# The output projection of four tiles as three one-pass products, and the last sums divided between TensorE and VectorE

## The edit

Tile 0 of the projection stays in fp32. For tiles 1 to 4 ScalarE rounds `w_out` and the tile's inputs to fp32r, VectorE and GpSimd subtract the rounded part (the rest of `w_out` is written over it), and each product becomes three products of parts. The rounded weights stand in slots 0 and 3, so the two late modulation slices move ahead of the projection, and their two bias products into tile 0; small products of the identity (`clock`, `clock_on`) take the old places. All four weight slots are released by the projection's last tile. The gather of results has one DMA for each tile in place of two. TensorE adds the residual and the two rows of tiles 0 and 2 as products with the identity into PSUM, for tiles 1 and 3 the residual and a sum that VectorE has made, and of tile 4 the first half; VectorE adds the second. The norm reads PSUM, every tile has an output buffer of its own, and the last store is split in two.

```diff
+DVE_SUMS = (1, 3)
...
+        def out_part(name, slot):
+
+            whole = over_it(name, KT * SL, slot3 - 4 * SLOT * (RING - 1 - slot))
+            return whole[:, :].rearrange("p (k n) -> p k n", k=KT)
+
+        out_hi = [out_part(f"out_hi{half}", (0, 3)[half]) for half in range(2)]
+        out_lo = [out_part(f"out_lo{half}", (1, 2)[half]) for half in range(2)]
...
+        y_hi = [r.rearrange("p (k n) -> p k n", k=KT) for r in (ab_r[:, KT * TOK + 7168:KT * TOK + 8192], cd_r[:, 1536:2560])]
+        yret_lo = ab_r[:, 0:2560].rearrange("p (t m n) -> p t m n", t=NT, m=CB)
+        yconv_lo = cd_r[:, CB * TOK:2 * CB * TOK].rearrange("p (m t) -> p m t", m=CB)
...
+        out_high_done = lambda half, c: (4, 10)[half] - 3 + c
+        y_high_done = lambda t, group: (5, 11, 13, 15)[t - 1] + group
+        out_low_done = lambda half: (1, 5)[half]
+        y_low_done = lambda t: (3, 7, 9, 11)[t - 1]
...
+        def sum_bank(t, half):
+
+            return bank[(2 * t + half) % 8]
...
+        def out_low_part(eng, half, c):
+
+            two = slice(2 * c, 2 * c + 2)
+            return eng.tensor_tensor(out_lo[half][:, two, :], wide(ADA_ALL + N_IN + half)[:, two, :], out_hi[half][:, two, :],
+                                     ALU.subtract)
...
+            if item == FIRST_EXPERT_ITEM:
+                eng.wait_ge(wout_mm, 2 * NT - 1 + (slot in (2, 3)))
+            elif slot == 3 and len(before) == 1:
...
+            both_rows = y_rows.rearrange("(j t p) n -> t p j n", j=2, t=NT)
             for t in range(NT):
-                for j in range(2):
-                    sp.dma_start(got[:, t, j, :], y_rows[j * TOK + P * t:j * TOK + P * t + P, :]).then_inc(got_in[t], 16)
+                sp.dma_start(got[:, t, :, :], both_rows[t]).then_inc(got_in[t], 16)
 
             for t in range(NT):
-                sp.wait_ge(out_ready, t + 1)
                 dst = y_prompt[0] if t == 0 else y_sample[0, P * (t - 1):P * t, :]
-                sp.dma_start(dst, outb[:, t % 2, :]).then_inc(stored[t % 2], 16)
-            sp.wait_ge(stored[0], 16 * 3)
-            sp.wait_ge(stored[1], 16 * 2)
+                if t < NT - 1:
+                    sp.wait_ge(out_ready, 2 * t + 2)
+                    sp.dma_start(dst, outb[:, t, :]).then_inc(stored, 16)
+                    continue
+                for half in range(2):
+                    cols = slice(SL * half, SL * half + SL)
+                    sp.wait_ge(out_ready, 2 * t + half + 1)
+                    sp.dma_start(dst[:, cols], outb[:, t, cols]).then_inc(stored, 16)
+            sp.wait_ge(stored, 16 * (NT + 1))
...
+            def y_low(t):
+
+                for group in range(2):
+                    pool.wait_ge(high_act, y_high_done(t, group))
+                    whole, low = y_part(t, group)
+                    pool.tensor_tensor(low, whole, y_hi[(t - 1) % 2][:, CB * group:CB * group + CB, :],
+                                       ALU.subtract).then_inc(low_pool, 1)
+
+            pool.wait_ge(high_act, out_high_done(0, 3))
+            pool.wait_ge(wout_mm, 1)
+            out_low_part(pool, 0, 3).then_inc(low_pool, 1)
+            y_low(1)
+            pool.wait_ge(high_act, out_high_done(1, 3))
+            pool.wait_ge(wout_mm, 2)
+            for c in (2, 3):
+                out_low_part(pool, 1, c).then_inc(low_pool, 1)
+            y_low(2)
+            pool.wait_ge(mod_out[3], 16)
+            rows_back(3)
             for t in range(NT):
-                if t == 2:
-                    pool.wait_ge(scale2_ready, 1)
+                if t in (1, 2):
+                    y_low(t + 2)
...
             gather_rows(0, idx[:, 1:2])
-            pool.wait_ge(mod_out[3], 16)
-            rows_back(3)
             pool.wait_ge(xe_mm, 2)
...
+            late_mod_sum(0)
             mod_row(MOD_TURNS[-1][-1])
 
+            def out_high(half):
+
+                landed(act, ADA_ALL + N_IN + half)
+                act.wait_ge(mod_mm, LATE_MODS[half] + 1)
+                for c in range(4):
+                    two = slice(2 * c, 2 * c + 2)
+                    act.activation(out_hi[half][:, two, :], wide(ADA_ALL + N_IN + half)[:, two, :], ACT.Copy).then_inc(high_act, 1)
+
+            def y_high(t):
+
+                if t == 1:
+                    act.wait_ge(modrow_mm, ADA_ALL - ADA_FIRST)
+                elif t == 2:
+                    act.wait_ge(scale2_ready, 1)
+                else:
+                    act.wait_ge(wout_mm, 2 * (t - 2) + 2)
+                for group in range(2):
+                    act.activation(y_hi[(t - 1) % 2][:, CB * group:CB * group + CB, :], y_part(t, group)[0],
+                                   ACT.Copy).then_inc(high_act, 1)
+
+            late_mod_sum(1)
+            out_high(0)
+            late_mod_row(0)
+            late_mod_row(1)
+            act.wait_ge(modrow_ev, ADA_ALL - ADA_FIRST)
+            act.dma_start(mod_rows[3].rearrange("s (h n) -> s h n", h=2), late_row[96:98, :, :]).then_inc(mod_out[3], 16)
+            y_high(1)
+            out_high(1)
+            y_high(2)
+
             for t in range(NT):
+                if t in (1, 2):
+                    y_high(t + 2)
...
+            act.activation(hstat[:, 1, :], hstat[:, 0, :], ACT.Sqrt)
+            act.wait_ge(y_all, 1)
             for t in range(NT):
-                if t == 0:
-                    act.wait_ge(y_all, 1)
-                act.wait_ge(x2_ready, t + 1)
                 if t >= 1:
-                    act.wait_ge(ssq3_done, t)
-                act.activation(sq7, x[:, t, :], ACT.Square, accum_out=stat[:, 0, t:t + 1]).then_inc(ssq3_done, 1)
+                    act.wait_ge(ssq3_done, 2 * t)
+                for half in ((1, 0) if t == NT - 1 else (0, 1)):
+                    if t == NT - 1 and half == 1:
+                        act.wait_ge(x2_dve, 4)
+                        src = x[:, t, SL:D]
+                    else:
+                        act.wait_ge(x2_mm, 2 * t + half + 1)
+                        src = sum_bank(t, half)[:, :]
+                    act.activation(sq7[:, SL * half:SL * half + SL], src, ACT.Square, scale=1.0 / 32.0,
+                                   accum_out=stat[:, 3 * half, t:t + 1]).then_inc(ssq3_done, 1)
...
+            def late_mod(n):
+
+                s = LATE_MODS[n]
+                landed(pe, N_IN + s)
+                w = wide(N_IN + s)
+                for kt in range(KT):
+                    j = kt % 4
+                    last = pe.matmul(bank[2 + n][32 * j:32 * j + 32, :], cs[:, kt, :], w[:, kt, :],
+                                     start=(kt < 4), stop=(kt >= 4))
+                last.then_inc(mod_mm, 1)
+
+            def late_mod_row(n):
+
+                pe.wait_ge(mod_ev, LATE_MODS[n] + 1)
+                if n == 0:
+                    pe.wait_ge(modrow_ev, len(ROW_MODS))
+                    pe.wait_ge(mod_ev, LATE_MODS[0])
+                    pe.wait_ge(b_late_in, 16 * 2)
+                pe.matmul(bank[7 - n][96:98, :], k("sel_rows")[0:SUM_ROWS + 1, 0:2], late_sum[n][0:SUM_ROWS + 1, :],
+                          start=True, stop=True).then_inc(modrow_mm, 1)
+
...
+                else:
+                    late_mod(0)
...
+            late_mod(1)
...
+                if n == 2:
+                    pe.wait_ge(mod_ev, ADA_ALL)
+                if t == 1:
+                    pe.wait_ge(high_act, out_high_done(half, 3))
+                    pe.wait_ge(low_dve, (3, 5)[half])
+                    pe.wait_ge(low_pool, out_low_done(half))
+                if t >= 1 and half == 0:
+                    pe.wait_ge(high_act, y_high_done(t, 1))
+                    pe.wait_ge(low_pool, y_low_done(t))
                 w = wide(ADA_ALL + N_IN + half)
                 for kt in steps:
+                    if t >= 1:
+                        low = y_part(t, kt // CB)[1][:, kt % CB, :]
+                        last = split_product(bank[n % 4][:, :], (y_hi[(t - 1) % 2][:, kt, :], low),
+                                             (out_hi[half][:, kt, :], out_lo[half][:, kt, :]), kt == 0, kt == KT - 1)
+                        continue
...
                 project(t, 0)
+                if t == 0:
+                    late_mod_row(0)
+                    late_mod_row(1)
...
+            def clock_on(turns):
+
+                for _ in range(turns):
+                    pe.matmul(bank[3][:, 0:P], ident, ident, start=True, stop=True)
...
-            late_mod(0)
-            late_mod(1)
+            clock(14)
             router_T(NT - 1)
             clock(2)
             router(NT - 1)
             slots(NT - 2)
             picked_rows(NT - 2)
-            late_mod_row(0)
-            late_mod_row(1)
+            clock_on(5)
             ranks(NT - 1)
...
+            def sum_rows(t, rows_, first, last_, halves=(0, 1)):
+
+                for half in halves:
+                    for n, r in enumerate(rows_):
```

(145 more changed lines are left out.)

## The computation

```
out = jnp.concatenate([y_conv, y_ret], axis=-1) @ w_out
x = x + g1 * m                                   # residual after the mixer
xn = rmsnorm(x, norm_ffn_g) * (1 + sc2) + sh2    # second norm
x = x + g2 * hier_moe(xn, ...)                   # sum over a token's two experts
y = rmsnorm(x, final_norm_g)
```

## Where the time went without the edit

| what | before |
|---|---|
| median of three runs | 674.67 us |
| the profiled execution's own time | 675.08 us |
| its span | 673.3 us |
| TensorE busy | 588.2 us, 87% |
| VectorE busy | 307.8 us, 46% |
| ScalarE rounding one 128x1024 piece (L804) | 1062 ns |
| GpSimd subtracting one 128x1024 piece (L638) | 2452 ns |
| GB/s in slices 20 to 24 of 40 (336.7 to 420.8 us) | 127, 67, 338, 414, 353 |
| granted TensorE clock in the last two slices | 0.5, 0.5 |

### One profiled run, no edit

The page is one execution under the profiler, slowest core; times in us unless marked ns, Lnnn a source line. Parts: engine busy times, 40 slices in busy tenths (PEclk is TensorE's granted clock), DMA queues, the critical chain, the costliest instruction groups (busy, mean ns, idle before and its releaser), DMA issues.

```text
span 673.3 us, 8667 instructions
## 1 busy us (share of the span) xinstructions
PE 588.2 (87%) x3540; PEld 403.5 (60%) x3540; DVE 307.8 (46%) x627; ACT 140.8 (21%) x270; POOL 137.8 (20%) x113
## 2 busy tenths in 40 slices
PE   3799999999999989989999999999998887778600
PEld 3579999988888865644555586555554444444200
DVE  1432118706330545715366844554553655333446
ACT  5325431122313143320211221111010000000012
POOL 0042734343342200020000103122221112111100
PEclk9989999999999999989999988999998889999955
DMA  7986240330303369687631899999999999999984
GB/s 278 386 297 221 66 144 1 126 113 12 126 1 124 106 227 393 246 329 301 241 127 67 338 414 353 417 418 418 419 416 419 420 417 418 421 419 419 375 313 172
DMA packets 50315, 183.81 MB, mean 273 GB/s; under 512 B 5924, under 2 KB 6100, under 8 KB 38880
## 3 DMA queue, kind: packets, MB, share of 16 engines
q1 hardware_dynamic: 42092, 161.59, 61.3%
q0 software_dynamic: 7216, 18.99, 7.8%
q10 hardware_dynamic: 964, 2.63, 1.1%
HBM read 172.79 MB, written 16.81 MB: 282 GB/s over the span
## 4 chain that ended last, share of the span: by engine, by line
PE 70%; DMA 15%; SPq 6%; DVE 5%; ACT 2%; issue 1%; POOLq 0%; DVEq 0%; ACTq 0%
PE bank L1046 10%; PE bank L1047 10%; PE bank L1374 9%; PE bank L1220 9%; PE bank L1048 9%; DMA ring<-in_w_up_e 8%; PE bank L1394 4%; DMA arena_ab<-in_w_up_e 4%; PE bank L1005 3%; PE bank L1317 2%; SPq L483 2%; PE bank L1022 2%; SPq L482 2%; PE bank L1366 1%; PE bank L1100 1%; SPq L491 1%
## 5 line engine op out<-in xcount | busy, mean ns | idle before, releaser
L1374 PE MATMUL bank<-ring,arena_ab 128*64 128x256 f32 x352 | 83.3, 392 | 12.1 <-DMA ring<-in_w_up_e 11.7
L638 POOL TENSOR_TENSOR w_lo<-ring,w_hi 128x1024 fp32r<-128x1024 f32 x25 | 61.3, 2452 | 112.6 <-ACT w_hi L804 112.6
L1378 PE MATMUL bank<-ring,arena_ab 128*64 128x256 f32 x352 | 83.4, 392 | 0.0
L1374 PEld LDWEIGHTS bank<-ring,arena_ab 128*64 128x64 f32 x352 | 48.8, 141 | 49.6 <-DMA ring<-in_w_up_e 20.4
L1478 DVE TENSOR_TENSOR arena_ab<-arena_ab,bank 64x256 f32<-64x256 f32 x32 | 19.5, 610 | 114.0 <-ACT arena_ab L960 114.0
L1046 PE MATMUL bank<-xn_hi,w_hi 128*128 128x320 f32 x192 | 62.1, 323 | 3.1 <-DVE xn_lo L1478 2.9
L1046 PE MATMUL bank<-w_hi,xn_hi 128*128 128x512 f32 x160 | 63.3, 396 | 0.0
L1047 PE MATMUL bank<-w_lo,xn_hi 128*128 128x512 f32 x160 | 62.9, 393 | 0.0
L1048 PE MATMUL bank<-w_hi,xn_lo 128*128 128x512 f32 x160 | 62.8, 393 | 0.0
L1047 PE MATMUL bank<-xn_lo,w_hi 128*128 128x320 f32 x192 | 59.9, 312 | 0.0
L1048 PE MATMUL bank<-xn_hi,w_lo 128*128 128x320 f32 x192 | 59.7, 311 | 0.0
(11 more groups left out here) (254 smaller groups left out, 968.6 us busy)
## 6 DMA issues: line engine op xcount, KB each, us to landing
ring<-in_w_ada SPq DMA_DIRECT2D x11, 2048.0 KB, 12.8
ring<-in_w_down_e SPq DMA_DIRECT2D x22, 1024.0 KB, 25.6
ring<-in_w_gate_e SPq DMA_DIRECT2D x22, 1024.0 KB, 23.2
ring<-in_w_up_e SPq DMA_DIRECT2D x22, 1024.0 KB, 26.1
ring<-in_w_in SPq DMA_DIRECT2D x6, 2048.0 KB, 7.8
arena_ab<-in_w_down_e SPq DMA_DIRECT2D x15, 512.0 KB, 23.8
x<-in_w_gate_e SPq DMA_DIRECT2D x5, 1024.0 KB, 25.0
arena_ab<-in_w_gate_e SPq DMA_DIRECT2D x5, 1024.0 KB, 24.8
```

The lines of the kernel that those rows point to most:

```text
L638: pool.tensor_tensor(as_piece(w_lo[p_ % 2], p_), piece_of(w, p_), as_piece(w_hi[p_ % 2], p_), ALU.subtract).then_inc(w_lo_ready, 1)
L1374: pe.matmul(bank[2 + p_][0:BLK, 0:DE], lhs, w_gate(s)[:, kt, :], start=(kt == 0), stop=(kt == KT - 1))
L1378: last = pe.matmul(bank[2 + p_][BLK:2 * BLK, 0:DE], lhs, w_up(s)[:, kt, :], start=(kt == 0), stop=(kt == KT - 1))
```

## Measured

The kernel now needs 0.74% less time.

The changed kernel took 668.8 us (median of four runs, 668.57 to 670.74) against 674.16 us before (now the median of four runs, 673.26 to 674.99); the ratio is 0.9926, with a 95% interval from 0.9907 to 0.9944. That is 5.4 us, less than half of the 12.5 us forecast. The profiled execution of the change is the longest of its four (670.74 us, span 669.1 us against 673.3 us), so between the two traces there are 4.2 us.

A forecast was written before the change was run, and what follows sets the result against it. TensorE and VectorE were taken to bound the middle, then transfers the expert loop. Projection 6 us earlier and filler 1.5 us made transfers about 7.5 us earlier; with the tail's 5 us, 12.5 us in all: 662 us, range 655 to 670.

The forecast's parts named there:

- the splitting of the weights: Start of the projection: rounding and subtracting just hide behind tile 0, with 0.5 us allowed.
- The shorter products: Projection after tile 0: a half tile takes 5.5 us in place of 6.96 us; 9.7 us stay on the path.
- The late modulation: Partly moved ahead of or inside tile 0; with the two bias products it costs about 3 us.
- its bias products: Two products, 2.38 us before, now ahead of or inside tile 0; part of the cost of about 3 us.
- The filler: After the projection, in the old places: shorter than what moved away, 1.5 us more gained.
- The transfers: Expert loop: weights wait for the projection, so the transfers follow it and end about 7.5 us earlier.
- The tail: After the gather: TensorE adds and no tile waits for a store; last scaling about 5 us earlier relative to the gather.
- The way to a slower kernel that was named: Weight split stalls TensorE 6 us and the tail's products run at half clock: 677 us; chance of slower 0.08.
- the tail's products at half clock: After the gather: 15 products take 26 us in place of 13 us, some 8 us more than VectorE took.

The follow-up runs named there:

- the projection's part alone: The changed kernel with the sums, gathers and output buffers of the kernel before: 675.51 us, ratio 1.0009.
- the tail's part alone: The kernel before with only the change's sums on TensorE and VectorE, one gather and one output buffer per tile: 670.63 us, ratio 0.9930.

## Review

### Why the prediction was wrong

The kernel was forecast at 662 us and took 668.8 us. The step that failed is the splitting of the weights (ScalarE rounds them, VectorE and GpSimd subtract the rounded part, which leaves the rest): it was said to hide behind tile 0 for 0.5 us, and it cost TensorE 8.5 us, which is the whole gain of the projection. From the start of tile 1 to the end of the last tile's first half the kernel took 58.1 us, before and after. The forecast took GpSimd's 2.45 us from the input projection, gave VectorE's subtractions no duration, and overlooked that the change sets VectorE and GpSimd to subtract at the same time.

- **The main cause.** VectorE's operations on two SBUF operands ran at about half speed or less while GpSimd subtracted: five 128x1024 subtractions took 2.07 us each, where eight of them, with no subtraction on GpSimd, took 1.22 us each, and the residual's 128x512 add took 2.17 us in place of 0.69 us. The rest of `w_out`'s second half was therefore ready at 323.2 us, 5.75 us after TensorE wanted it. After that idle time the granted clock was 0.56 on average from 324 to 330 us, and the second half of tile 1 took 8.57 us (323.26 to 331.83 us) where the first half had taken 5.85 us (311.67 to 317.52 us): 2.7 us more. With GpSimd's subtractions for `w_out` and for tiles 1 and 2 moved to VectorE, and the rest of the kernel as in the change, the wait was 1.12 us, the clock stayed at 1.00, and the kernel took 661.49 us, 13.2 us below before. This is shown, not only argued, and it rules out that VectorE merely had too much in its queue, for it had seven operations more.
- **How they slow each other.** The residual's first add with both operands in SBUF began at 303.72 us, beside a GpSimd subtraction that ended at 305.36 us (303.01 + 2.35), and was through at 305.91 us, 0.55 us behind it. The second ended at 318.74 us (316.58 + 2.16), 0.54 us behind a pair of GpSimd subtractions that ended at 318.20 us (311.88 + 6.32). An add with one operand in PSUM, in the same stretch, kept its 0.69 us. The Trainium skill, page "SBUF — State Buffer", section "SBUF: two separate sides", says that VectorE and GpSimd share one pair of SBUF ports as an exclusive lock: a VectorE operation with two SBUF inputs and a GpSimd operation that reads SBUF exclude each other, and the one that comes second waits for the other's end. The trace agrees, by the ends of these two adds.
- **The shorter products** (three one-pass products in place of one in fp32) were sized nearly rightly: the last tile's first half took 5.70 us (364.06 to 369.76 us) against 5.5 us forecast and 6.96 us before. By the forecast's own 6.96 and 5.5 us seven halves would save 10.2 us, where it wrote 9.7 us; at 1.26 us each they save 8.8 us. From the start of tile 2 to the end of the last tile's first half that brought 6.3 us (34.82 us against 41.14 us).
- **The late modulation** (the products with the last two slices of the adaLN weights) **and its bias products**, now ahead of tile 1, cost 1.2 us (tile 1 begins at 311.67 us in place of 310.43 us), against 3 us forecast.
- **The filler** (small products of the identity in the old places of the late modulation) was to be 1.5 us shorter than what it replaced; the stretch from the last tile's first half to the first expert was 1.4 us longer (36.9 us against 35.55 us). Of this 0.8 us lie ahead of the filler, where VectorE chooses experts: 12.4 us (369.76 to 382.16 us) in place of 11.6 us, since one small operation there took 1.02 us beside a fill of a buffer by GpSimd, in place of 0.24 us. With no rests made the fill stood earlier in that part, which took 11.6 us again. The first 28 instructions of the filler took 4.83 us, 0.17 us each (the four that follow later 0.45 us, 0.11 us each), where the late modulation had taken 3.57 us; the granted clock was 0.50 from 384 to 386 us and 0.67 from 386 to 388 us (1.00 in both before). That TensorE idled more ahead of the filler (1.10 us in place of 0.58 us) is a likely reason, not a tested one. With the rests on VectorE this stretch was still 0.4 us longer than before (35.96 us), not 1.5 us shorter, and between the first expert and the gather 1.9 us were gained that nothing in the forecast names; so that kernel's 661.49 us lie near the 662 us forecast in part by luck.
- **The transfers** did follow the projection, as was said: with no rests made at all (TensorE multiplying the rounded parts three times instead) the last tile's first half ended 9.2 us earlier than in the change, and the kernel took 660.35 us, 8.4 us less. It is only that there was nothing to follow: the changed kernel with the tail of before measured 675.51 us against 674.73 us, a ratio of 1.0009 (0.9992 to 1.0027). In the change itself the first expert began 2.55 us later than before and the gather 1.03 us later, so 1.5 us were made up in the expert loop.
- **The tail** (the last sums on TensorE and VectorE) was sized rightly: 25.3 us from the gather's first issue to the end in place of 30.5 us, 5.2 us against 5 us forecast, and 25.3 to 25.4 us in the runs with the rests moved or left out. Alone it made the kernel 4.1 us faster, and the projection's part alone nothing, so the measured gain is the tail's. Its size is not sure in every run: with the tail's part alone this stretch took 28.7 us, at a granted clock of 0.65 from 640 to 644 us, and 2.0 us of that run's gain lay ahead of the gather, for a reason that stays open.
- The way to a slower kernel that was named, a stall of 6 us in the weight split, came nearly in full; the other half of it, the tail's products at half clock, did not in the change: the granted clock was 1.00 from 640 to 664 us.

### What to carry to other kernels

Two engines that hold each other up, as VectorE and GpSimd did here on operands in SBUF, are one engine in the sum: where such work is divided between them, price it as their queue taken together, and try VectorE alone (here eight subtractions alone took 9.2 us, and five beside GpSimd's 10.1 us). A mean taken from a stretch in which the neighbour was idle says nothing about a stretch in which it isn't; look for operations of the same shape with an operand in PSUM to tell the two apart. And a wait of TensorE has a second price in the clock that follows it: here 2.7 us on top of 5.75 us.

### What was not expected of the hardware

A fill by GpSimd is enough to hold up a small operation of VectorE. The last tag product of 128x32 (one of the operations with which VectorE chooses experts) took 0.24 us the first time and 1.02 us beside a GpSimd fill of 128x1024 (0.95 us), in the changed kernel, from its timeline:

```profile
380.33 0.24 DVE L1926 TENSOR_SCALAR b_ada_rows<-arena_cd,kept 128x32 f32<-128x32 f32 x1
381.09 1.02 DVE L1926 TENSOR_SCALAR b_ada_rows<-arena_cd,kept 128x32 f32<-128x32 f32 x1
```

```profile
381.12 0.95 POOL L769 MEMSET arena_cd<- 128x1024 f32 x1 [14.17 <-PE bank L1140]
```

In the changed kernel with the tail of before that second one took 1.01 us, and with the rests on VectorE 1.06 us, each time beside the fill; in the kernel before, where the same fill stood at 329.81 us, no operation of this kind took more than 0.24 us. GpSimd's own subtractions were held up too: two of 128x1024 took 6.32 us together, where one took 2.35 us and, in the input projection, 2.46 us on average.
